# The end of a two-layer decoder step rearranged: final norm weight applied ahead, the last square summed by TensorE, epsilon as the bias of the root, y scaled in five groups and stored by SyncE

## What was changed

- The last norm's weight is multiplied into x by ScalarE, tile by tile, right behind each tile's square. The final scaling multiplies by 1/root alone, in five instructions of 2, 4, 4, 4 and 2 tiles.
- Of the 16 squares of the last norm GpSimd adds 15. TensorE multiplies their sum and the 16th square by the mean matrix in two steps that accumulate in one bank.
- In every norm of the model and in the eight group norms of layer 1, VectorE no longer adds epsilon: ScalarE's square root reads the PSUM bank with epsilon as its bias. TensorE's wait for that addition becomes a wait for the root.
- y is stored by SyncE in five transfers, each when its group is scaled.
- GpSimd stores `f_new` before it sums the squares of the down projection, not behind them, in both layers.

```diff
+Y_PARTS = ((0, 2), (2, 6), (6, 10), (10, 14), (14, 16))
...
+        eps = sb("eps", [P, 1])
...
             ffn(C_F1, d["wf_up1"], d["wf_down1"])
+            for n, part in enumerate(Y_PARTS):
+                t = slice(*part)
+                sp.wait_ge(y_ready, n + 1)
+                sp.dma_start(o["y"][:, t, :], x[:, t, :]).then_inc(y_stored, 16)
+            sp.wait_ge(y_stored, 16 * len(Y_PARTS))
...
@@ TensorE
-                    wait(pe, b_gvar, u)
+                    wait(pe, b_groot, u)
...
             ffn(1, C_F1, N_F1, EA_F1, ED_F1, 3)
-            norm(4)
+            wait(pe, sq_added, 5 * KT - 1)
+            mm(ps[:, M0, 0:T], mean_mat[:], sumsq[:], True, False)
+            wait(pe, squared, 5 * KT)
+            mm(ps[:, M0, 0:T], mean_mat[:], work[:, 1, :], False, True).then_inc(mean_ready, 1)
...
@@ ScalarE
             def norm(k):
-                wait(act, var_ready, k + 1)
-                A(rstd[:], rstd[:], ACT.Sqrt).then_inc(root_ready, 1)
+                wait(act, mean_ready, k + 1)
+                A(rstd[:], ps[:, M0, 0:T], ACT.Sqrt, bias=eps[:, 0:1]).then_inc(root_ready, 1)
...
                 A(work[:, buf, :], x[:, t.value, :], ACT.Square).then_inc(squared, 1)
-                if k is not None:
+                if k == 4:
+                    at = t.value
+                    w = norm_w[:, 4, at:at + 1] if isinstance(at, int) else norm_w[:, 4, bass.ds(at, 1)]
+                    A(x[:, at, :], x[:, at, :], ACT.Copy, scale=w).then_inc(y_weighted, 1)
+                elif k is not None:
                     input_high(k, t.value)
...
             def b_norm_root(u):
-                wait(act, b_gvar, u.plus(1))
-                A(b_r[:], b_r[:], ACT.Sqrt).then_inc(b_groot, 1)
+                wait(act, b_gms, u.plus(1))
+                A(b_r[:], ps[:, M2, 0:T], ACT.Sqrt, bias=eps[:, 0:1]).then_inc(b_groot, 1)
...
@@ VectorE
-                wait(dve, mean_ready, k + 1)
-                TS_(rstd[:], ps[:, M0, 0:T], EPS, None, ALU.add).then_inc(var_ready, 1)
...
-                wait(dve, b_gms, u.plus(1))
-                TS_(b_r[:], ps[:, M2, 0:T], EPS, None, ALU.add).then_inc(b_gvar, 1)
...
             norm(4)
-            for t in range(KT):
-                STT(x[:, t, :], x[:, t, :], norm_w[:, 4, t:t + 1], rstd[:], ALU.mult, ALU.mult).then_inc(y_ready, 1)
+            for first, last in Y_PARTS:
+                t = slice(first, last)
+                wait(dve, y_weighted, last)
+                TT(x[:, t, :], x[:, t, :], rstd[:].unsqueeze(1).to_broadcast([P, last - first, T]),
+                   ALU.mult).then_inc(y_ready, 1)
...
@@ GpSimd
+            G.memset(eps[:], EPS).then_inc(eps_ready, 1)
...
-                with pool.Fori(0, KT // 2) as i:
+                with pool.Fori(0, tiles // 2) as i:
                     for j in range(2):
                         add_square(sq0.plus(j).add(i, 2), work[:, j, :])
+                if tiles % 2:
+                    add_square(sq0.plus(tiles - 1), work[:, 0, :])
...
-                residual(k + 1, Count(KT * (k + 1)))
                 pool.wait_ge(f_kept, first + 2 * FT)
                 pool.dma_start(o["fconv"][layer], f_new[:]).then_inc(f_new_out, 16)
+                residual(k + 1, Count(KT * (k + 1)), tiles=KT - layer)
...
             ffn(1, 3)
-            for t in range(4):
-                until(y_ready, 4 * (t + 1))
-                pool.dma_start(o["y"][:, 4 * t:4 * t + 4, :], x[:, 4 * t:4 * t + 4, :]).then_inc(y_stored, 16)
-            pool.wait_ge(y_stored, 64)
             pool.wait_ge(f_new_out, 32)
```

More of the change, by code:

```diff
@@ L286, in trunk @@
             "w_high", "w_low", "front_done", "chunk_done", "proj_taken", "res_added"))
-        consts_in, norm_w_in, y_ready, y_stored = map(sem, (
-            "consts_in", "norm_w_in", "y_ready", "y_stored"))
+        consts_in, norm_w_in, y_weighted, y_ready, y_stored = map(sem, (
+            "consts_in", "norm_w_in", "y_weighted", "y_ready", "y_stored"))
         x_in = [sem(f"x_in{n}") for n in range(4)]
@@ L292, in trunk @@
             "act_own", "dve_own", "pool_own", "pool_passed", "pe_passed"))
-        squared, sq_added, mean_ready, var_ready, root_ready = map(sem, (
-            "squared", "sq_added", "mean_ready", "var_ready", "root_ready"))
+        squared, sq_added, mean_ready, eps_ready, root_ready = map(sem, (
+            "squared", "sq_added", "mean_ready", "eps_ready", "root_ready"))
         hn_hi_ready, hn_lo_ready, rstd_ready, part_high, part_low, late_in = map(sem, (
@@ L327, in trunk @@
             "gb_faded", "gb_spread", "b_cmr", "b_yraw", "b_ysr", "b_gsum"))
-        b_yst, b_decayed, b_sadd, b_spr, b_yg, b_gsq, b_gms, b_gvar, b_groot, b_gn, b_ghi, b_glo = map(sem, (
-            "b_yst", "b_decayed", "b_sadd", "b_spr", "b_yg", "b_gsq", "b_gms", "b_gvar", "b_groot", "b_gn", "b_ghi",
+        b_yst, b_decayed, b_sadd, b_spr, b_yg, b_gsq, b_gms, b_groot, b_gn, b_ghi, b_glo = map(sem, (
+            "b_yst", "b_decayed", "b_sadd", "b_spr", "b_yg", "b_gsq", "b_gms", "b_groot", "b_gn", "b_ghi",
             "b_glo"))
@@ L854, in _ @@
             act.wait_ge(consts_in, N_CONSTS)
+            act.wait_ge(eps_ready, 1)
             def gates(j):
@@ L986, in half @@
                     down(Count(c0 + 2 * FH).add(h, C_FHALF), Count(ed0).add(h, KT),
-                         Count(KT * (k + 1)) if h == 1 else None, last, 2 if layer == 0 and h == 1 else None)
+                         Count(KT * (k + 1)) if h == 1 else None, last, (4 if layer else 2) if h == 1 else None)
                 half(0)
@@ L1731, in add_square, with residual @@
                 G.tensor_tensor(sumsq[:], sumsq[:], square, ALU.add).then_inc(sq_added, 1)
-            def residual(norms, sq0, used=None, layer=None):
+            def residual(norms, sq0, used=None, layer=None, tiles=KT):
                 until(mean_ready, norms)
```

## The program it belongs to

```python
D_MODEL = 2048; D_FF = 5632; EPS = 1e-6; DEPTH = 2

def _rmsnorm(x, w):
    y = x * lax.rsqrt(jnp.mean(x * x, axis=-1, keepdims=True) + EPS)
    return y * w

def _gated_group_rmsnorm(y, z, w):            # in layer 1's mixer, 8 groups
    g = (y * jax.nn.silu(z)).reshape(..., B_GROUPS, B_DINNER // B_GROUPS)
    g = g * lax.rsqrt(jnp.mean(g * g, axis=-1, keepdims=True) + EPS)
    return g.reshape(y.shape) * w

for i in range(DEPTH):
    x = x + mixer_i(_rmsnorm(x, norm_mix[i]))       # also returns its new states
    u, fb = _causal_dwconv(_rmsnorm(x, norm_ffn[i]) @ f_w_up[i], buf, f_conv_w[i], f_conv_b[i])
    g, val = jnp.split(u, 2, axis=-1)
    x = x + (jax.nn.silu(g) * val) @ f_w_down[i]    # fb, the last rows of u, is an output
y = _rmsnorm(x, norm_final)
```

## Baseline

| what | value |
|---|---|
| median of 3 runs | 3099.92 us (3099.76 to 3100.35) |
| the profiled execution | 3098.6 us, span 3097.0 us |
| busy: TensorE, VectorE, ScalarE, GpSimd | 3052.3, 2178.9, 1452.7, 572.0 us |
| mean granted TensorE clock | 0.993 |
| last matmul of the last projection | starts 3076.36 us, 0.29 us long |
| the root of the last norm (ScalarE) | starts 3080.03 us |
| scaling of y (VectorE) | 3082.49 to 3089.45 us |
| last of the four stores of y issued (GpSimd) | 3089.74 us |
| a store of y, 576 KB: issue to landing, median | 3.3 us |
| VectorE, two operands: 128x288 (L1195), 128x1024 (L1154) | 454 and 1180 ns |

### One profiled run, no edit

One profiled execution on the slowest core, in us unless ns is written; L12 is line 12 of the kernel. 1 busy time (PEld: TensorE's weight loads), 2 busy tenths in 40 slices (PEclk: granted clock), 3 DMA queues, 4 the chain that ended last, 5 costly groups with the idle time before them and its releaser, 6 DMA issues.

```text
span 3097.0 us, 63913 instructions
## 1 busy us (share of the span) xinstructions
PE 3052.3 (99%) x23196; PEld 2998.3 (97%) x23196; DVE 2178.9 (70%) x3617; ACT 1452.7 (47%) x2222; POOL 572.0 (18%) x1144
## 2 busy tenths in 40 slices
PE   7999999999999999999999999999999999999997
PEld 7999999999999999999999999999999999999997
DVE  6666667777546777558999888787777764677754
ACT  5333435444434444445555455444554443444442
POOL 2111112111000111112454323234311100011101
PEclk8999999999999999999999999999999999999998
DMA  6454545444455444555555655555444445544444
GB/s 214 160 194 151 193 156 171 168 165 166 150 168 173 163 164 153 168 184 180 211 213 208 234 187 205 205 207 200 168 162 165 167 148 165 177 164 163 154 163 144
DMA packets 92274, 545.95 MB, mean 176 GB/s; under 512 B 11784, under 2 KB 12624, under 8 KB 45024
## 3 DMA queue, kind: packets, MB, share of 16 engines
q1 hardware_dynamic: 72736, 466.98, 44.3%
q0 software_dynamic: 19392, 76.98, 6.6%
HBM read 510.92 MB, written 32.99 MB: 176 GB/s over the span
## 4 chain that ended last, share of the span: by engine, by line
PE 97%; DVE 1%; DMA 0%; issue 0%; ACT 0%; POOL 0%; SPq 0%; DVEq 0%; POOLq 0%; ACTq 0%
PE ps L436 30%; PE ps L437 30%; PE ps L438 30%; PE ps L445 6%; PE ps L466 1%; DVE hn_lo L1185 0%; DMA fconv_out<-f_new 0%; DVE w_lo L1154 0%; DVE x L1712 0%; DMA x<-x_in 0%; DVE rstd L1177 0%; DVE w_lo L1228 0%; DVE sumsq L1634 0%; DVE a_rows L1262 0%; DVE b_io L1639 0%
## 5 line engine op out<-in xcount | busy, mean ns | idle before, releaser
L436 PE MATMUL ps<-hn_hi,w_hi 128*128 128x288 f32 x4896 | 1462.0, 299 | 18.5 <-DVE hn_lo L1185 10.3
L437 PE MATMUL ps<-hn_lo,w_hi 128*128 128x288 f32 x4896 | 1446.9, 296 | 0.0
L438 PE MATMUL ps<-hn_hi,w_lo 128*128 128x288 f32 x4896 | 1442.5, 295 | 0.0
L1154 DVE TENSOR_TENSOR w_lo<-w_raw,w_hi 128x1024 fp32r<-128x1024 f32 x960 | 1122.1, 1180 | 378.6 <-ACT w_hi L776 287.7
L436 PEld LDWEIGHTS ps<-hn_hi,w_hi 128*128 128x128 f32 x4896 | 920.1, 188 | 28.7 <-issue 23.0
L438 PEld LDWEIGHTS ps<-hn_hi,w_lo 128*128 128x128 f32 x4896 | 924.6, 189 | 0.0
L437 PEld LDWEIGHTS ps<-hn_lo,w_hi 128*128 128x128 f32 x4896 | 922.2, 188 | 1.2
L776 ACT ACTIVATE w_hi<-w_raw 128x1024 fp32r<-128x1024 f32 x480 | 508.3, 1059 | 545.8 <-PE ps L438 514.9
L781 ACT ACTIVATE w_hi<-w_raw 128x1024 fp32r<-128x1024 f32 (+1 forms) x480 | 444.7, 926 | 479.3 <-PE ps L438 465.3
L437 PE MATMUL ps<-act_lo,w_hi 128*128 128x288 f32 x1408 | 415.4, 295 | 0.0
L438 PE MATMUL ps<-act_hi,w_lo 128*128 128x288 f32 x1408 | 415.0, 295 | 0.0
(11 more groups left out here) (289 smaller groups left out, 3213.6 us busy)
## 6 DMA issues: line engine op xcount, KB each, us to landing
w_raw<-wf_up_in SPq DMA_DIRECT2D x176, 1024.0 KB, 4.8
w_raw<-wf_down_in SPq DMA_DIRECT2D x128, 704.0 KB, 4.1
w_raw<-wb_in_in SPq DMA_DIRECT2D x80, 1024.0 KB, 4.9
w_raw<-wa_in_in SPq DMA_DIRECT2D x47, 1024.0 KB, 4.9
w_raw<-wb_out_in SPq DMA_DIRECT2D x32, 1024.0 KB, 5.0
w_raw<-wa_out_in SPq DMA_DIRECT2D x16, 1024.0 KB, 4.9
b_sT<-b_sT_in POOLq DMA_DIRECT2D x32, 512.0 KB, 4.5
b_s<-b_s_in POOLq DMA_DIRECT2D x32, 512.0 KB, 4.0
```

The source lines that it names most:

```text
L436: nc.tensor.matmul(out, w_hi[:, s, col], hi[:, t, :], start=first and k == 0, stop=False)
L437: nc.tensor.matmul(out, w_hi[:, s, col], lo[:, t, :], start=False, stop=False)
L438: m = nc.tensor.matmul(out, w_lo[:, s, col], hi[:, t, :], start=False, stop=end)
L1154: TT(w_lo[:, s, cols], w_raw[:, s, cols], w_hi[:, s, cols].bitcast(F32), ALU.subtract).then_inc(w_low, 1)
```

## Forecast, written ahead of the run

TensorE was taken to bound the kernel, busy for 3052 of 3097 us. Gains of 2.6 us at the end and 1.5 us in the middle summed to 4.1 us, giving 3095.8 us, range 3093.6 to 3098.0.

## Measured

The kernel needs nearly the same time, 0.30% less.

| | before | after |
|---|---|---|
| median of 8 runs each | 3099.99 us (3098.32 to 3100.40) | 3090.38 us (3089.23 to 3091.08) |
| span of the profiled execution | 3097.0 us | 3088.7 us |
| its time | 3098.6 us | 3090.28 us |

The ratio is 0.9970, with a 95% interval of 0.9962 to 0.9979: 9.6 us faster, 0.31%. The range given (3093.6 to 3098.0) doesn't hold it; the forecast had the right direction and less than half of the size (4.1 us). The gain is beyond the 0.2% within which the time was given a chance of 0.85 to stay.

The account below looks back on a forecast made before the run.

Parts of the forecast that it names:

- the term for the stores: At the kernel's end: SyncE issues sooner than GpSimd and the last store has two tiles, not four; 0.5 us gained.
- The end up to the landing: Behind the last projection: a shorter serial chain through root, scaling and stores of y; 2.6 us gained.
- 0.6 for the root: At the end: the last norm's root starts near 3079.4 instead of 3080.03 us, held by table load; 0.6 us, not 1.6.
- 1.5 for the scaling: At the end: scaling y in five instructions takes 5.4 us where 16 took 6.96; 1.5 us gained.
- The middle: Ahead of the end: convolution state stored before the squares, and an earlier group norm root; 1.5 us gained.
- TensorE's 1.0 us stall between the layers: Layer 0's early convolution state store removes VectorE's 7.32 us wait and with it TensorE's 1.0 us stall for w_lo.
- The last group norm's stall: The group norm's root comes 0.5 us earlier, shortening TensorE's stall for b_out_lo from 1.5 to 1.0 us.
- The other side: In eight group norms: TensorE waits for exposed table load and root, adding 13.8 us, about 3109.6 us; slower, chance 0.02.

## Review

### Why the prediction fell short: a drain that no row of the sum held

**The main cause.** The change gave 9.6 us (3099.99 to 3090.38), and the largest single piece, 3.4 us, is GpSimd's closing DRAIN, the instruction with which an engine ends its program. In the kernel before, GpSimd issued the stores of y and waited for them, and only when they had landed, at 3093.2 us, did it run this drain, 3415 ns long; nothing else was left to do. In the changed kernel SyncE stores and waits, GpSimd has nothing more to do from 3068 us on, and its drain is over at 3072.7 us, while TensorE still works; SyncE's own takes 13 ns. With nothing changed but the engine that waits for the stores (GpSimd instead of SyncE), the changed kernel took 3095.3 us instead of 3090.4, with a GpSimd drain of 4.6 us behind the landing. With nothing changed in the kernel before but that SyncE issues and awaits the stores, it took 3095.0 us instead of 3099.6.

With all of the change but its storing engine, that is with GpSimd issuing and awaiting the stores, the kernel took 3095.95 us beside 3099.64 for the kernel before. So all the rest of the change is worth 3.7 us, and the storing engine the remaining 5.6 us down to 3090.38.

**The step that failed.** It is the term for the stores. The forecast put 0.5 us on SyncE issuing sooner and a smaller last store landing sooner, and nothing on what the storing engine does behind its last wait: its sum for the end went to the landing of the last store and stopped there, as if the program ended with it. The change of the storing engine alone measured 4.6 us in the kernel before, 3.4 of it the drain. The profile of the kernel before held the sign: the last store starts at 3089.74 us and a store takes 3.3 us to land, which makes 3093.0, while the span ends at 3097.0. The 4 us between had no name in the timeline or the chain of waits, whose last piece is the issue of that store:

```profile
3088.04 0.53 POOL y_out L1949
3088.57 1.16 issue
3089.73 0.02 POOLq L1951
3089.74 0.53 POOL y_out L1949
```

They were taken as fixed. They belonged to the engine that waits, and the change moved the wait.

**The end up to the landing: right, and nearly in size.** The forecast was 2.6 us: 0.6 for the root, 1.5 for the scaling, 0.5 for the stores. From VectorE's last addition to x, the root started after 2.67 instead of 3.33 us (0.66), with the table load as what holds it, as foreseen. The scaling ended after 10.42 instead of 12.75 us; less the head start of 0.60 us that it had, that is 1.73. The wait for the stores had passed after 13.69 instead of 16.51 us, so the end up to there gave 2.82 us, and 0.5 of it is the stores.

That these 0.5 us came out as forecast is in part luck, for they are the difference of two larger terms. With GpSimd issuing the same five stores the landing came 1.4 us later (15.06), and behind the end of the scaling it then took 4.6 us to the landing, against 3.8 in the kernel before. So the quicker scaling alone lost 0.9 us again in the stores, and SyncE gave 1.4. The smaller last store, which the forecast counted on, gave little: the two tiles took 3.2 us to land from SyncE and 4.3 from GpSimd, where four took 3.4 before.

**The middle: right in mechanism.** The forecast was 1.5 us ahead of the last addition to x; the two traces differ by 2.1 (3076.70 to 3074.61). TensorE's 1.0 us stall between the layers is gone, and with the convolution state stored early as the only change it is gone as well.

The last group norm's stall fell from 1.5 to 1.2 us, forecast to 1.0. As at the end of the kernel, ScalarE's table load (1.28 us) is now what the root waits for: it ended at 2180.85 us and the root started at 2180.91. In the kernel before, VectorE's addition, which starts when the mean is ready, stood 1.13 us behind the start of the load, so the load's last 0.15 us lay under the addition; now they hold the root up. And the root that reads the PSUM bank with its bias takes 0.50 us, where the one before took 0.45. The rows, two of the kernel before and then two of the changed kernel:

```profile
2181.88 1.28 ACT L1099 ACT_TABLE_LOAD   x1
2183.01 0.46 DVE L1632 TENSOR_SCALAR sumsq<-ps 128x288 f32<-128x288 f32 x1 [0.46 <-PE ps L445]
```

```profile
2179.57 1.28 ACT L1114 ACT_TABLE_LOAD   x1
2180.91 0.50 ACT L1114 ACTIVATE sumsq<-ps,eps 128x288 f32<-128x288 f32 x1
```

A third piece wasn't in the sum: behind the first norm TensorE's stall fell from 7.1 to 6.7 us, since there, too, VectorE's addition left the chain. Before and after:

```profile
PE ps L436 <- DVE w_lo L1154: 7.1, 1, 7.1
PE ps L443 <- DVE w_lo L1169: 6.7, 1, 6.7
```

The rest, about 0.4 us, is no effect of the change that can be named: in the first 60 us the granted clock was 0.86 in the profiled execution before and 0.94 in the one after, and it was 0.94 also with the convolution state alone stored early, which alters nothing in that stretch. Four profiled executions whose middle is that of the changed kernel reach the last addition to x between 3073.83 and 3074.90 us, so a single pair of traces can't settle 0.4 us.

**What adds up.** The miss of 5.5 us (9.6 measured, 4.1 forecast) is 3.4 for the drain, 0.2 at the end up to the landing and 0.6 in the middle; 1.3 us remain that the two traces don't hold, since the profiled execution of the kernel before was 1.4 us faster than its median, and the one after 0.1 us. One thing may belong there, and is open: where the convolution state is stored late, two of three profiled executions had a further stall of TensorE of 1.0 to 1.3 us between 1500 and 1600 us; where it is stored early, none of five had. Eight executions are too few to call it shown.

**The other side.** The fear that TensorE would wait for the root in eight group norms (13.8 us) was unfounded: with epsilon as the bias of the root as the only change, no such wait appears and the kernel took 3098.0 us beside 3099.6. At the last group norm the load starts behind ScalarE's last square and 1.13 us before the mean is ready, so by an estimate from the rows above it holds the root up by about 0.2 us and not by its whole 1.28. In the changed kernel TensorE is busy for all of the 634 us from 1366 to 2000 us, in which six of the eight group norms have their root (start and end, length, then TensorE's busy time):

```profile
1366.00:2000.00 634.00, 634.00 (x5076) 610.61 (x5076) 544.82 (x928) 336.14 (x548) 220.95 (x379) 1.00 0.57 205
```

### What to carry to other kernels

Follow the chain to the last instruction of the span, not to the last landing: where the two lie microseconds apart, ask which engine closes its program in between. Let the engine that has the last wait be one whose closing is short, here SyncE (13 ns) and not GpSimd (3.4 to 4.6 us behind its wait), and give GpSimd its last work early enough that its drain runs beside other work. A change of the issuing engine has to be costed in three terms: the handover and issue, the landing, and what that engine still does behind it.

### What the runs showed of the hardware that was not expected

- GpSimd's closing DRAIN has no fixed length. It took 3.4 to 3.5 us where GpSimd had issued the stores of y and waited for their landing, 4.56 us behind GpSimd's last wait where SyncE had issued them (in both kernels that had this; in one of them that wait was for a store of its own, the convolution state's), and 5.6 us when it came right behind GpSimd's own last issue (6117 ns from 3085.6 us, less the 0.55 us of the issue). In the changed kernel 5718 ns less the 1.1 us of the addition that was still running give 4.6 again. What it does in this time, and what its length depends on, the traces don't show.
- The engine that issues also changes the landing: 3.0 us for a store of 576 KB from SyncE and 4.0 from GpSimd in the changed kernel, 2.8 and 3.3 us in the kernel before; for the last store of the changed kernel, 288 KB, 3.2 and 4.3 us. GpSimd's first issue came 0.57 us behind the scaled group (3080.86 to 3081.43), SyncE's 0.03 (3080.56 to 3080.59). The Trainium skill, page "DMA: Bandwidth & Descriptors", section "Specifications", puts the latency to the first byte at about 1 us for the software path of GpSimd and 0.6 for the hardware path. The direction agrees with the traces; all in all the wait passed 1.4 us later with GpSimd in the changed kernel, more than these two latencies differ by.
